# Forty unused matmuls of 512 columns put in front of the third modulation piece, and a later place for the spatial-gating setup

**Profile.** The page is one execution under the profiler, slowest core; times in us unless marked ns, Lnnn a source line. Parts: engine busy times, 40 slices in busy tenths (PEclk is TensorE's granted clock), DMA queues, the critical chain, the costliest instruction groups (busy, mean ns, idle before and its releaser), DMA issues.

```text
span 1300.5 us, 21745 instructions; the slowest of 8 cores (1296.9 to 1300.5 us)
## 1 busy us (share of the span) xinstructions
PE 1236.8 (95%) x7481; PEld 662.0 (51%) x7481; DVE 769.9 (59%) x1478; ACT 584.7 (45%) x1088; POOL 134.0 (10%) x164
## 2 busy tenths in 40 slices
PE   3299999999999999999999999999999999999995
PEld 0156565555555555545444555554555555454543
DVE  4287856545454554568777768754545455454577
ACT  5349443333333333367534665433333333333474
POOL 0000000000000000055220230000000000000060
PEclk9599999999999999999999999999999999999998
DMA  9989936524342433311100025521303031100025
GB/s 256 200 140 172 160 62 114 98 41 92 64 92 46 91 66 66 66 33 34 33 1 1 1 55 100 106 40 27 65 1 66 1 66 33 34 1 1 1 86 191
DMA packets 23881, 91.08 MB, mean 70 GB/s; under 512 B 2768, under 2 KB 10192, under 8 KB 15696
## 3 DMA queue, kind: packets, MB, share of 16 engines
q0 software_dynamic: 9392, 67.34, 29.2%
q1 hardware_dynamic: 14384, 22.35, 5.6%
HBM read 145.43 MB, written 11.01 MB: 120 GB/s over the span
## 4 chain that ended last, share of the span: by engine, by line
PE 87%; DMA 5%; DVE 3%; ACT 2%; issue 2%; POOL 1%; SPq 0%; DVEq 0%; ACTq 0%; POOLq 0%
PE ps L1032 35%; PE ps L1006 34%; PE ps L1272 5%; PE ps L1185 4%; PE ps L1155 3%; DMA ring<-w_pack 2%; PE ps L848 2%; DMA xT_sb<-x_pack 2%; ACT hT_sb L708 1%; DMA arena<-wsp_pack 1%; PE ps L587 1%; PE ps L642 1%; PE ps L1187 1%; DVE xT_sb L1311 1%; DVE hT_sb L711 1%
## 5 line engine op out<-in xcount | busy, mean ns | idle before, releaser
L745 DVE SCALAR_TENSOR_TENSOR xT_sb<-ps,modT,xT_sb 128x512 f32<-128x512 f32 (+3 forms) x728 | 459.1, 637 | 432.4 <-PE ps L1032 386.5
L1032 PE MATMUL ps<-arena,ring 128*128 128x384 bf16 (+3 forms) x2624 | 521.9, 343 | 1.0 <-DVE arena L755 0.9
L1006 PE MATMUL ps<-hT_sb,ring 128*128 128x384 bf16 (+2 forms) x2592 | 519.7, 345 | 0.0
L1012 ACT ACTIVATE arena<-ps 128x384 bf16<-128x384 f32 (+3 forms) x324 | 169.8, 528 | 498.9 <-PE ps L1006 498.8
L1032 PEld LDWEIGHTS ps<-arena,ring 128*128 128x128 bf16 x2624 | 253.9, 98 | 217.3 <-issue 2.2
L1006 PEld LDWEIGHTS ps<-hT_sb,ring 128*128 128x128 bf16 x2592 | 251.1, 98 | 216.3 <-issue 0.2
L1014 ACT ACTIVATE arena<-arena 128x384 bf16<-128x384 bf16 (+3 forms) x324 | 180.6, 561 | 26.9
L562 POOL DMA_DIRECT2D ring<-w_pack x62 | 33.2, 536 | 843.1 <-PE ps L587 307.6
L634 POOL TENSOR_TENSOR sq<-sq 128x512 f32<-128x512 f32 (+3 forms) x77 | 88.8, 1153 | 181.0 <-ACT sq L630 175.0
L630 ACT ACTIVATE sq<-xT_sb 128x512 f32<-128x512 f32 (+1 forms) x88 | 50.2, 578 | 46.7 <-DVE xT_sb L745 30.9
L639 ACT ACTIVATE sq<-xT_sb 128x384 bf16<-128x384 f32 (+3 forms) x128 | 55.3, 496 | 25.7 <-DMA xT_sb<-x_pack 12.0
(11 more groups left out here) (102 smaller groups left out, 541.4 us busy)
## 6 DMA issues: line engine op xcount, KB each, us to landing
ring<-w_pack POOLq DMA_DIRECT2D x62, 1024.0 KB, 9.3
xT_sb<-x_pack SPq DMA_DIRECT2D x3, 1536.0 KB, 25.5
xT_sb<-x_pack SPq DMA_DIRECT2D x2, 2048.0 KB, 18.8
y_pack<-xT_sb SPq DMA_DIRECT2D x8, 512.0 KB, 2.8
y_pack<-xT_sb SPq DMA_DIRECT2D x8, 384.0 KB, 2.8
ring<-w_pool POOLq DMA_DIRECT2D x1, 1024.0 KB, 24.2
y_pack<-xT_sb SPq DMA_DIRECT2D x4, 256.0 KB, 3.0
arena<-sp_pack POOLq DMA_DIRECT2D x1, 736.0 KB, 25.2
```

The lines of the kernel that those rows point to most:

```text
L745: nodes.append(S.op("dve", lambda e: e.scalar_tensor_tensor(out=xs, in0=P_(v)[:, 0:n], scalar=mcol(l, vG, dco), in1=xs, op0=ALU.mult, op1= ...
L1006: mms = [(lambda e, dc=dc: e.matmul(P_(v)[:, 0:n], pv(key, 512)[:, dc, fc * 128:(fc + 1) * 128], hT.ap()[:, dc, c0:c0 + n], start=(dc == 0 ...
L1012: ev = S.op("act", lambda e: e.activation(out=av, in_=P_(v)[:, 0:n], func=AF.Relu), reads=[(v.key, 0, 1)], writes=ak, cost=c_act(n), vbs=[v])
L1032: mms.append((lambda e, fc=fc, av=av: e.matmul(P_(v)[:, 0:w], pv(key, 1024)[:, fc, dco * 128:(dco + 1) * 128], av, start=(fc == 0), stop=( ...
```

**Starting point.**

| what | value |
|---|---|
| time, median of 3 runs | 1302.1 us (1301.3 to 1302.87) |
| time of the profiled execution | 1302.05 us |
| span of its slowest core (core 3) | 1300.5 us (cores: 1296.9 to 1300.5) |
| TensorE busy | 1236.8 us, 95% |
| VectorE busy | 769.9 us, 59% |
| ScalarE busy | 584.7 us, 45% |

**Task.**

```python
def trunk(...):
    for i in range(DEPTH):
        sh1, sc1, g1, sh2, sc2, g2 = ada_modulation(c, w_ada[i], b_ada[i])  # silu(c) @ w_ada + b_ada
        h = modulate(x, norm_g[i, 0], sh1, sc1)      # rms_norm(x) * (1 + sc1) + sh1
        if i % 2 == 0:
            y, nb = pool_mixer(h, ...)   # trailing means of 2, 4, 8, 16 tokens, minus the token, times w_pool
        else:
            y, vr = sgu_mixer(h, ...)    # spatial gating in chunks of 128 tokens
        x = x + g1 * y
        h = modulate(x, norm_g[i, 1], sh2, sc2)
        x = x + g2 * channel_mlp(h, mlp_w1[i], mlp_w2[i])
    return rms_norm(x, final_g), ...
```

**Patch.** After the pooling weights are scaled, and before pieces 4 and 5, the new function records one chain of 40 matmuls, each `ones` (128x128) by `ones` read four times over (128x512). They write a PSUM bank that nothing reads. A new attribute, `earliest`, gives the scheduler's model a time before which an operation doesn't start; it is 41 for the new chain. The same attribute moves the loads of the spatial-gating setup to 300 in the model and its computation to 400. It orders the instructions and puts no wait into the program.

```diff
@@ Sched.op, Sched.chain
+        n.earliest = self.earliest
@@ schedule
-                    u.start = ready(u)
+                    u.start = max(u.earliest, ready(u))
@@ emit_all
-            n.start = 0.0
+            n.start = n.earliest
@@
+    def keep_busy(k):
+
+        v = S.vb("ps")
+        S.chain([(lambda e, v=v: e.matmul(P_(v), ones.ap(), bcast(ones.ap(), [0, 4], [1, 128]), start=True, stop=True),
+                  [("ones", 0, 1)], 512) for _ in range(k)], v)
@@
+    S.base, S.earliest = 41.0, 41.0
+    keep_busy(40)
+    S.earliest = 0.0
     for a in (4, 5):
         S.base = 50.0
         ada_piece(0, a)
@@ sgu_setup
+        S.earliest = 300.0
         S.op("sp", lambda e: e.dma_start(out=w32, in_=d_wsp.ap()), writes=wk, stream="s_wsp", cost=0.1, nbytes=524288)
         ...
+        S.earliest = 400.0
         for gi in range(4):
             S.op("dve", lambda e, gi=gi: e.tensor_tensor(out=wsp[:, gi, :, :], in0=w32[:, gi, :, :], in1=m32, op=ALU.mult),
         ...
+        S.earliest = 0.0
```

More of the change, by code:

```diff
@@ L65 @@
     __slots__ = ("eng", "subs", "deps", "cost", "prio", "stream", "vbs", "idx", "table", "after", "nbytes", "evac",
-                 "start", "fin", "done", "left", "users", "pos", "snap", "sig", "sigval", "swaits", "glue")
+                 "earliest", "start", "fin", "done", "left", "users", "pos", "snap", "sig", "sigval", "swaits", "glue")
     def __init__(self, eng, cost, prio, stream, idx):
@@ L80, in __init__ @@
         self.evac = []
+        self.earliest = 0.0
         self.glue = None
```

**Outcome.** New time over old: 0.9979, so close to no change.

The changed kernel took 1299.68 us (median of 14 runs, 1298.81 upwards) against 1302.16 us for the kernel before, run in turns with it. The ratio is 0.9979, with a 95% interval from 0.9971 to 0.9987: 2.5 us or 0.2% faster, and clear of the noise. Times are medians of all executions; in a few of them the cores of one die ran 5 to 19% longer at a lower clock, which moves a median by at most 0.2 us, and the ratios leave them out. In the profiled execution the slowest core's span went from 1300.5 to 1298.1 us; the spans of all eight are 1295.5 to 1298.1 us.

The account below looks back on a forecast made before the run. TensorE, busy from piece 4 to the tail, was taken to set the end; 2.2 to 2.8 us saved, 0 to 0.3 us cost and nothing for the setup gave about 2.1 us less: 1300.0 us, 8 in 10 between 1297.8 and 1302.3.

Parts of the forecast that it names:

- Main cause: Before piece 4, TensorE idles 10.95 us and restarts at the lower clock; added matmuls from 47.4 us raise it before piece 4.
- That lost TensorE time stays in the end time: From piece 4's landing at 58.3 us to the tail, time TensorE loses was claimed to stay in the end time.
- The reason given: From piece 4's landing at 58.3 us to the tail, TensorE was claimed to be busy without a break.
- The saving: In the 48 pooling matmuls 2.0 and 2.6 us, in piece 4's matmuls 0.2 us: 2.2 to 2.8 us saved.
- What the added matmuls cost: Ahead of piece 4, 40 matmuls take 11 us, end near 58.4 us and cost 0 to 0.3 us.
- The moved setup: Spatial-gating setup, small work that hardly delays TensorE: given nothing, with up to 1 us either way for the reordering.
- The sum: Whole kernel: about 2.1 us less, 1300.0 us, just short of 0.2%.
- Its likeliest outcome: Whole kernel: time within 0.2% of the kernel before, chance 0.55; faster by over 0.2% had 0.36, slower 0.09.
- The other side: Before piece 4, all 40 stay at 0.43 us, delay it 6.3 us: about 1306 us; slower had chance 0.09.

**Why the prediction was right.**

**Main cause.** TensorE's clock has risen before the third modulation piece (piece 4) is used. In the kernel before, TensorE idles about 10 us ahead of that piece and then runs its 32 matmuls and much of the next 48, those of the pooling mixer, at 1.2 GHz: the 48 took 8.68 to 10.23 us on the eight cores, 9.5 us in the mean. After, they take 7.58 or 7.59 us on every core, and the 32 take about 0.80 instead of 1.01 us: 2.1 us saved in the mean (9.5 - 7.6 + 0.2). With the order of all engines kept and the forty matmuls cut to 16 columns each, the 48 took 8.6 to 10.2 us again, and of the 2.5 us only 0.84 us stayed; with 32 full ones in that same order the kernel was 1.89 us faster than with forty small ones on the same chip. That pair separates the clock from the order. The Trainium skill, "TensorE: Matmul & The Clock Gate", section "What's actually happening", says that an idle TensorE stands at 1.2 GHz and that sustained activity lifts it to 2.4 GHz; this case's rows agree, with 0.50 granted at 45 to 50 us, 0.73 at 50 to 55 us under the added matmuls, and 1.00 at 60 to 65 us.

**That lost TensorE time stays in the end time** was right. With 16 more of the added matmuls the kernel took 3.55 us more, by the 3.46 us that they cost at full clock (16 x 0.2165 us). VectorE, busy all but 0.1 us from 80 to 95 us, hid none of it. And wherever the setup was moved, the stretch from the end of the 48 matmuls to the end of the span is 1230.2 to 1230.4 us on every core of six profiled executions, whenever the 48 ended. The reason given, that TensorE is busy from there to the tail without a break, is not exact: on core 3 of the kernel before it waited 0.93 us near 214 us, and 1.4 us near 800 us.

**The saving** was forecast at 2.2 to 2.8 us, 2.0 and 2.6 of it in the 48 matmuls of two cores. Both cores gave it: 9.60 and 10.23 became 7.58 us. Over the eight cores the mean is 2.1, since the forecast had looked at two cores of the slower half.

**What the added matmuls cost** was mis-sized. They were to end near 58.4 us as piece 4 lands and to cost 0 to 0.3 us. They took 9.87 to 11.48 us. On six of eight cores piece 4 had landed 0.4 to 1.8 us before its first matmul, against 0.14 us on every core of the kernel before: 0.6 us lost in the mean, about 1.65 us on the worst core. Its matmuls began at 58.35 us in the mean, against 57.49 before, 0.9 us later; the other 0.3 us is no cost of theirs, since piece 3's matmuls, ahead of them, began 0.3 us later too. So the mean core gained 1.25 us by the end of the 48 matmuls (68.00 to 66.75 us), and the core on which they end last 2.0 us (69.87 to 67.85 us).

**The moved setup** was given nothing, with up to 1 us either way, and that was the wrong centre. Alone it brought 0.93 us (ratio 0.9991, 0.9982 to 1.0000). From the end of the 48 matmuls to the end of the span the eight cores took 1230.3 to 1231.5 us before, 1231.0 in the mean, and 1230.3 us on all of them after: 0.7 us less. The traces show two parts. The first: a load of 512 KB that lands 6.3 to 14.3 us after its issue, beside the loads of weights, had its reader in VectorE's order where TensorE waits on VectorE. On the core where it came latest before, TensorE lost 0.93 us; with the added matmuls alone it lost 1.8 to 2.2 us on three cores, and the kernel gained 1.05 us only. Moved to 407 us the reader waits for nothing. The second is at the end, which the forecast did not consider: SyncE's last output issue took up to 1.75 us in the kernel before (1.04 in the mean of the cores), up to 1.01 us with the added matmuls alone, and 0.43 or 0.44 us on every core of the six profiled executions with the setup moved; from TensorE's last matmul to the end of the span it was 13.5 to 14.9 us before and 13.7 us after. Why the one follows from the other was not tested.

**The sum.** In the mean core's span (1299.0 to 1297.0 us) the parts add up: 2.1 saved by the clock, less 0.6 for the added matmuls and 0.3 that lay ahead of them, and 0.7 from the setup make 1.9 of 2.0 us. From slowest core to slowest core (1300.5 to 1298.1 us) 1.1 us came by the end of the 48 matmuls and 1.3 us behind it. So the cost and the setup were off in opposite directions, by some 0.5 and 0.7 to 0.9 us, and 1299.68 us lies near the 1300.0 us forecast partly by luck. The forecast's own terms give 1.9 to 2.8 us less, with 2.35 in the middle; it took 2.1, which is 0.16%. Its likeliest outcome, within 0.2% (0.55), was not the one that came: 0.21%, with an interval of 0.13 to 0.29%, lies just on the side that had 0.36.

**The other side**, with all forty at the low clock and 1306 us, did not occur: on no core of the kernel after did they take over 11.5 us of the 17 that the low clock would need. It did not come up that too short a run of them has a risk too: with 32, one core idled 2.50 us, lost the clock and had 9.24 us again.

**Open.** Whether the two halves together are worth more than their sum (2.5 us against 0.93 + 1.05) lies within the intervals. What makes the setup's load land after 6.3 us on one core and 13.1 us on another in the same execution of the kernel before was not tested, nor what the setup's place has to do with the last output issue; the three long waits of TensorE with the added matmuls alone, against one before, are one execution each.

**What to carry to other kernels.**

Where TensorE waits long for a transfer ahead of work that sets the end, unused matmuls buy the full clock, and they pay when their run ends at the landing: after it they cost their own time one for one (3.55 us for 16 of 512 columns), and well before it a core can lose the clock again. With eight cores the slowest sets the time, so the count is chosen for the spread of the landings and not for their mean. Small loads that nobody needs soon should have their reader late in an engine's order: here VectorE, which takes its instructions in the program's order, waited up to 5.7 us for one and passed up to 2.2 us of it on to TensorE. And where a change moves something small, the span is compared behind it too, down to the last issue: a third of what the mean core gained here lay there.

**What the runs showed of the hardware.**

- The clock rose at different moments of the same dense work: the same forty matmuls took 9.87 to 11.48 us on the eight cores of one execution, and 32 of them 8.11 to 9.55 us on the eight cores of another.
- Idle stretches of 2.03 us and 1.85 us before piece 4 were followed by the full clock, and one of 2.50 us by a fall that came only after the work had begun again: 0.81 us for four matmuls at 58.50 us, 1.43 us at 59.21 us.
- The granted clock in the records can miss the low level: on core 1 of the kernel before it reads 1.00 throughout 25 to 100 us, while the 48 matmuls took 10.23 us there, more than the 9.60 us of core 3, whose records show 0.50. Durations of a known shape are the surer reading.
- In the profiled execution of the kernel after, all eight cores together held the full clock for over 1,100 us of nearly unbroken matmuls (mean 0.985 to 0.995 over the span).
- One issue of a transfer, the last of the output on SyncE, took 0.44 us or up to 1.75 us on the cores of one execution of the kernel before; the others of its kind there took 0.37 us at the median.
